# Two long scans a half block; the left factor's products summed on TensorE; chunk 0's two weighed halves of x summed on VectorE

**Profiler page.** One profiled execution on the slowest core, in us unless ns is written; L12 is line 12 of the kernel. 1 busy time (PEld: TensorE's weight loads), 2 busy tenths in 40 slices (PEclk: granted clock), 3 DMA queues, 4 the chain that ended last, 5 costly groups with the idle time before them and its releaser, 6 DMA issues.

```text
span 3292.6 us, 48294 instructions; the slowest of 8 cores (3242.0 to 3292.6 us)
## 1 busy us (share of the span) xinstructions
PE 2812.8 (85%) x16451; PEld 1392.3 (42%) x16451; DVE 1319.2 (40%) x2552; ACT 1081.5 (33%) x1977; POOL 1028.8 (31%) x1162
## 2 busy tenths in 40 slices
PE   1355798778998789999987899999999999987899
PEld 1244344434544344444443344444444444433454
DVE  4787155524343343411124444443434344432301
ACT  3423331331313322222144352525253535333220
POOL 3454363524525253524140120304040403023140
PEclk9666899989999899999999999999999999998899
DMA  9978586868668696755453434435454545343343
GB/s 133 168 124 152 154 226 186 219 183 229 196 160 234 187 245 166 240 158 201 165 183 126 154 116 144 176 132 187 145 178 144 180 141 179 130 157 87 87 138 134
DMA packets 170602, 546.65 MB, mean 166 GB/s; under 512 B 25244, under 2 KB 93116, under 8 KB 127804
## 3 DMA queue, kind: packets, MB, share of 16 engines
q1 hardware_dynamic: 114476, 498.21, 46.5%
q0 software_dynamic: 51152, 45.09, 11.0%
q10 hardware_dynamic: 4736, 0.26, 0.2%
HBM read 539.26 MB, written 96.14 MB: 193 GB/s over the span
## 4 chain that ended last, share of the span: by engine, by line
PE 71%; DMA 10%; DVE 7%; issue 5%; ACT 4%; POOL 2%; SPq 2%; DVEq 0%; ACTq 0%; POOLq 0%
PE bank L1292 25%; PE bank L1282 22%; PE bank L1302 6%; PE bank L1313 5%; PE bank L1323 4%; DMA trb<-sTr 3%; DMA W<-wup 3%; DMA xst<-xp 2%; DVE Gs L1643 1%; PE bank L1351 1%; PE bank L1273 1%; PE bank L1363 1%; PE bank L2190 1%; ACT HN L1449 1%; DVE Hm L1652 1%
## 5 line engine op out<-in xcount | busy, mean ns | idle before, releaser
L1282 PE MATMUL bank<-XT,W 128*128 128x512 bf16 x4096 | 962.9, 389 | 49.6 <-DMA W<-wup 23.2
L1292 PE MATMUL bank<-W,Hh 128*128 128x512 bf16 x4096 | 947.4, 385 | 1.2 <-DVE HNt L1700 1.0
L1878 POOL TENSOR_TENSOR Hh<-Hh 128x512 bf16<-128x512 bf16 x512 | 540.6, 1058 | 839.1 <-ACT Hh L1509 838.0
L1282 PEld LDWEIGHTS bank<-XT,W 128*128 128x128 bf16 x4096 | 393.3, 100 | 511.2 <-issue 108.7
L1292 PEld LDWEIGHTS bank<-W,Hh 128*128 128x128 bf16 x4096 | 391.3, 99 | 456.9 <-issue 42.1
L1509 ACT ACTIVATE Hh<-bank 128x512 bf16<-128x512 f32 x512 | 306.1, 598 | 770.6 <-PE bank L1282 769.0
L1755 DVE TENSOR_TENSOR scf<-bank,bias 128x512 f32<-128x512 f32 x248 | 160.4, 685 | 324.8 <-PE bank L1351 320.4
L1568 ACT ACTIVATE exb<-scf 128x512 bf16<-128x512 f32 x248 | 152.1, 628 | 259.7 <-DVE scf L1755 170.0
L1302 PE MATMUL bank<-W,XTg 128*128 128x512 bf16 x1024 | 229.0, 386 | 7.2 <-DVE HNt L1700 3.9
L1643 DVE TENSOR_TENSOR_SCAN Gs<-tA,Gs,rho 128x64 f32<-128x64 f32 x512 | 211.1, 475 | 0.0
L1802 POOL TENSOR_SCALAR rstd<-ssq 128x4 f32<-128x4 f32 x24 | 5.5, 228 | 627.3 <-ACT HNt L1494 626.5
(11 more groups left out here) (348 smaller groups left out, 2920.1 us busy)
## 6 DMA issues: line engine op xcount, KB each, us to landing
W<-wup SPq DMA_DIRECT2D x128, 1024.0 KB, 6.6
W<-wdn SPq DMA_DIRECT2D x128, 1024.0 KB, 5.3
W<-wglu SPq DMA_DIRECT2D x32, 1024.0 KB, 7.2
W<-wkvq SPq DMA_DIRECT2D x27, 1024.0 KB, 5.2
wyb<-sWy SPq DMA_DIRECT2D x48, 384.0 KB, 8.4
wup<-w_up POOLq DMA_DIRECT2D x16, 1024.0 KB, 14.9
wdn<-w_down POOLq DMA_DIRECT2D x16, 1024.0 KB, 12.7
R<-xp SPq DMA_DIRECT2D x8, 2048.0 KB, 16.2
```

The lines of the kernel that those rows point to most:

```text
L1282: ins = e.matmul(m.banks[b][:, 0:512], lhsT=W[:, kt, (ft % 4) * 128:(ft % 4 + 1) * 128], rhs=m.XT[:, kt, :], start=(kt == 0), stop=(kt == 7))
L1292: ins = e.matmul(m.banks[b][:, 0:512], lhsT=m.Hh[:, ft, r * 128:(r + 1) * 128], rhs=W[:, f, :], start=(ft == 0), stop=(ft == 31))
L1878: e.tensor_tensor(out=m.Hh[:, ft, :], in0=m.Hh[:, ft, :], in1=m.Hh[:, ft, :], op=ALU.mult).then_inc(*S["squared"].up((l, u, ft)))
```

**Old kernel.**

| | before |
|---|---|
| time, median of 3 runs | 3282.67 us (3279.46 to 3364.22) |
| profiled execution, its own time | 3294.16 us |
| span of its slowest core (cores 3242.0 to 3292.6) | 3292.6 us |
| PE, DVE, ACT, POOL busy | 85%, 40%, 33%, 31% |
| mean granted TensorE clock, by core | 0.936 to 0.942 |

**Computes.**

```python
def s5_mixer(u, h0_re, h0_im, a_re, a_im, log_dt, b_re, b_im, c_re, c_im, d_skip, w_glu):
    ...
    bu_re = jnp.einsum('blgc,gnc->blgn', uf, bb_re)
    bu_im = jnp.einsum('blgc,gnc->blgn', uf, bb_im)
    ...
    _, _, xr, xi = lax.associative_scan(_ssm_combine, (a_seq_re, a_seq_im, bu_re, bu_im), axis=1)
    y = (jnp.einsum('blgn,gcn->blgc', xr, c_re.astype(F32))
         - jnp.einsum('blgn,gcn->blgc', xi, c_im.astype(F32)))
    y = y.reshape(bsz, length, D_MODEL) + d_skip.astype(F32) * u.astype(F32)
    z = jax.nn.gelu(y).astype(u.dtype) @ w_glu
    ...
# layer 0: x + s5_mixer(rmsnorm(x)), then x + square(relu(rmsnorm(x) @ w_up)) @ w_down
# then one shared K|V projection; layer 1: window-128 attention over it, then the same kind of MLP
```

**Patch.** Three things. The scans: `tA` and `Gs` get 66 columns for each group and prompt, and one scan runs through all 4 groups of a prompt, 264 elements, where 4 scans of 64 ran; column 0 multiplies by 0 and column 1 adds the start state, and the multiplier is read from a tile `RT` that ScalarE fills anew for each half block. The left factor: GpSimd makes two products and no sum, in two tiles, and TensorE adds them in PSUM, in `w1` by a product with the identity where a transpose stood. In chunk 0 alone, the sum of `tA` and `tB` is made by VectorE. The steps `ut` and `y` that stood between scans now stand before or behind them. The state's end and start tiles share space otherwise than before.

```diff
@@ lay_out @@
-        self.tA = [sb("tA%d" % i, [128, 4, 2, 64], F32) for i in range(2)]
+        self.xin = [sb("tA%d" % i, [128, 2, 4, 66], F32) for i in range(2)]
+        self.tA = [t[:].rearrange("p s g k -> p g s k") for t in self.xin]
-        self.Gs = [sb("Gs%d" % i, [128, 4, 2, 65], F32) for i in range(2)]
+        self.run = [sb("Gs%d" % i, [128, 2, 4, 66], F32) for i in range(2)]
+        self.Gs = [t[:].rearrange("p s g k -> p g s k") for t in self.run]
+        self.RT = [sb("RT1", [128, 4, 66], F32)]
...
-        self.Lt2, self.R02 = [sb(n, [128, 4, 8, 16], F32) for n in ("Lt2", "R02")]
+        self.L2 = [[sb("L2", [128, 4, 8, 16], F32)]]
+        self.L2.append([sb("L2a", [128, 2, 8, 16], F32)])
...
+        self.L2[1].append(sb("L2b", [128, 2, 8, 16], F32))
@@ s5_steps @@
-        S += [("scan", g, 0, 0), ("scan", g, 0, 1)] + ([] if last else [("ut", g + 1)]) + [("scan", g, 0, 2), ("scan", g, 0, 3), ("m", g, 0)]
+        S += ([] if last else [("ut", g + 1)]) + [("scan", g, 0), ("m", g, 0)]
...
-            S += into(g + 1, 0) + ([("tabe", g + 2, 0)] if g % 8 < 6 else [])
-        S += [("scan", g, 1, 0), ("scan", g, 1, 1), ("y", g, 0)] + ([] if last else [("tabw", g + 1, 0)]) + [("scan", g, 1, 2), ("scan", g, 1, 3), ("m", g, 1)]
+            S += into(g + 1, 0) + [("rt", g + 1, 0)] + ([("tabe", g + 2, 0)] if g % 8 < 6 else [])
+        S += [("scan", g, 1), ("y", g, 0)] + ([] if last else [("tabw", g + 1, 0)]) + [("m", g, 1)]
@@ pe_w1 @@
-            ins = e.transpose(out=m.banks[b][:, q * 128:(q + 1) * 128], in_=m.Lt[h][:, q].rearrange("p t c -> p (t c)"), identity=m.identf[:])
+            out = m.banks[b][:, q * 128:(q + 1) * 128]
+            e.matmul(out, lhsT=m.Lt[h][:, q].rearrange("p t c -> p (t c)"), rhs=m.identf[:], start=True, stop=False)
+            ins = e.matmul(out, lhsT=self.left2(h, q), rhs=m.identf[:], start=False, stop=True)
@@ pe_w2 @@
-            ins = e.matmul(m.banks[b][:, q * 128:(q + 1) * 128], lhsT=m.Lt[h][:, q].rearrange("p t c -> p (t c)"), rhs=m.R0[h][:, q].rearrange("p t c -> p (t c)"), start=True, stop=True)
+            out, right = m.banks[b][:, q * 128:(q + 1) * 128], m.R0[h][:, q].rearrange("p t c -> p (t c)")
+            e.matmul(out, lhsT=m.Lt[h][:, q].rearrange("p t c -> p (t c)"), rhs=right, start=True, stop=False)
+            ins = e.matmul(out, lhsT=self.left2(h, q), rhs=right, start=False, stop=True)
@@ act_rt (new) @@
+        if g:
+            w.wait_ge(*S["scanned"].at((g - 1, h)))
+        e.copy(out=m.RT[h][:, :, 2:66], in_=ins_b(m.rho[:, gi:gi + 4], 2, 64)).then_inc(*S["rt_made"].up((g, h)))
@@ dve_x @@
-        e.tensor_tensor(out=m.tB[:] if k else m.tA[h][:], in0=xv, in1=ins_b(self.table("S" if k else "C", g, h), 2, 2), op=ALU.mult).then_inc(*S["x_weighed"].up((g, h, k)))
+        e.tensor_tensor(out=m.tB[:] if k else m.tA[h][:, :, :, 2:66], in0=xv, in1=ins_b(self.table("S" if k else "C", g, h), 2, 2), op=ALU.mult).then_inc(*S["x_weighed"].up((g, h, k)))
+        if k and g < 8:
+            xs = m.tA[h][:, :, :, 2:66]
+            w.wait_ge(*S["x_weighed"].last())
+            e.tensor_tensor(out=xs, in0=xs, in1=m.tB[:], op=ALU.add).then_inc(*S["x_added"].up((g, h)))
@@ dve_scan @@
+        G, x, rho = m.run[h], m.xin[h], m.RT[h][:].rearrange("p g k -> p (g k)")
         w.wait_ge(*S["x_begun"].at((g, h)))
+        w.wait_ge(*S["rt_made"].at((g, h)))
...
         for s in range(2):
-            e.tensor_tensor_scan(out=G[:, q, s, 1:65], data0=m.tA[h][:, q, s, :], data1=m.rho[:, gi:gi + 1].to_broadcast([128, 64]), initial=G[:, q, s, 0:1],
-                                 op0=ALU.add, op1=ALU.mult).then_inc(*S["scanned"].up((g, h, q)))
+            e.tensor_tensor_scan(out=G[:, s].rearrange("p g k -> p (g k)"), data0=x[:, s].rearrange("p g k -> p (g k)"), data1=rho, initial=m.mhalf[:, 0:1],
+                                 op0=ALU.add, op1=ALU.mult).then_inc(*S["scanned"].up((g, h)))
@@ pool_ml @@
-        e.tensor_tensor(out=m.Lt2[:], in0=ins_b(m.BC[1][:, gs, :], 2, 8), in1=ins_b(m.c2L[:, gs, :], 3, 16), op=ALU.mult).then_inc(*S["lt_made"].up())
-        w.wait_ge(*S["lt_made"].last())
-        e.tensor_tensor(out=Lt[:], in0=Lt[:], in1=m.Lt2[:], op=ALU.add).then_inc(*S["lt_made"].up((g, h)))
+        for i, t in enumerate(m.L2[h]):
+            part = slice(g * 8 + 4 * h + n * i, g * 8 + 4 * h + n * i + n)
+            e.tensor_tensor(out=t[:], in0=ins_b(m.BC[1][:, part, :], 2, 8), in1=ins_b(m.c2L[:, part, :], 3, 16), op=ALU.mult).then_inc(*S["lt_made"].up((g, h)))
@@ pool_xa @@
-        e.tensor_tensor(out=m.tA[h][:], in0=m.tA[h][:], in1=m.tB[:], op=ALU.add).then_inc(*S["x_summed"].up((g, h)))
+        if g >= 8:
+            xs = m.tA[h][:, :, :, 2:66]
+            e.tensor_tensor(out=xs, in0=xs, in1=m.tB[:], op=ALU.add).then_inc(*S["x_summed"].up((g, h)))
...
-        e.tensor_copy(out=m.Gs[h][:, :, :, 0], in_=m.H0[:, :, gi:gi + 4].rearrange("p s g -> p g s")).then_inc(*S["x_begun"].up((g, h)))
+        e.tensor_copy(out=m.tA[h][:, :, :, 1], in_=m.H0[:, :, gi:gi + 4].rearrange("p s g -> p g s")).then_inc(*S["x_begun"].up((g, h)))
```

More of the change, by code:

```diff
@@ L251, in lay_out @@
         self.yt = sb("yt", [128, 8, 128], F32)
-        self.H0, self.Gend, self.Hfin, self.Hpart = [sb(n, [128, 2, NG], F32) for n in ("H0", "Gend", "Hfin", "Hpart")]
-        self.Hre, self.Him = [sb(n, [64, 2, 64], F32) for n in ("Hre", "Him")]
+        self.H0, self.Gend, self.Hfin = [sb(n, [128, 2, NG], F32) for n in ("H0", "Gend", "Hfin")]
+        gs0 = self.run[0][0:64].rearrange("p s g k -> p (s g k)")
+        self.Hre, self.Him = [gs0[:, i * 128:(i + 1) * 128].rearrange("p (s g) -> p s g", s=2) for i in range(2)]
         self.ssqc = sb("ssqc", [128, 8], F32)
         self.rstdc = sb("rstdc", [128, 8], F32)
+        dead_mask = self.top
         self.mask2 = sb("mask2", [128, 128], F32)
+        self.ramp = sb("ramp", [128, 64], F32)
+        self.TH = sb("TH", [128, NG], F32)
+        self.quarter = sb("quarter", [128, 1], F32)
+        dead_ar = self.top
+        self.AR, self.AI, self.DT, self.XR = [sb(n, [128, NG], F32) for n in ("AR", "AI", "DT", "XR")]
         self.sgn = sb("sgn", [128, 1], F32)
[L259 to L262, removed]
+        self.A1i, self.Ht1, self.Ht2 = [sb(n, [128, NG], F32) for n in ("A1i", "Ht1", "Ht2")]
         dead_a2 = self.top
@@ L269, in lay_out @@
         self.sXT = self.nc.alloc_sbuf_tensor_at("sXT_l0", [128, 8, 64], BF16, offset=self.sb_base + dead_a2)
-        self.ssg = self.nc.alloc_sbuf_tensor_at("ssg_l0", [64, 256], F32, offset=self.sb_base + dead_ar)
+        self.ssg = self.nc.alloc_sbuf_tensor_at("ssg_l0", [64, 256], F32, offset=self.sb_base + dead_mask)
+        self.RT.insert(0, self.nc.alloc_sbuf_tensor_at("RT0", [128, 4, 66], F32, offset=self.sb_base + dead_ar))
         self.top = mark
@@ L274, in lay_out @@
         self.R0 = [sb("R0", [128, 4, 8, 16], F32) for i in range(2)]
-        self.Lt2, self.R02 = [sb(n, [128, 4, 8, 16], F32) for n in ("Lt2", "R02")]
+        self.L2 = [[sb("L2", [128, 4, 8, 16], F32)]]
+        self.R02 = sb("R02", [128, 4, 8, 16], F32)
         ta0 = dict(W1=sb("W1a", [128, 8, 192], BF16))
+        self.L2.append([sb("L2a", [128, 2, 8, 16], F32)])
         assert self.top <= mark + 16384, self.top - mark
@@ L890, in s5_steps @@
             S += [("tabe", g, 0), ("tabe", g, 1), ("tabt", g, 0), ("tabt", g, 1), ("tabw", g, 0), ("tabw", g, 1)]
-            S += [("ut", g)] + into(g, 0) + [("tabe", g + 1, 0)] + into(g, 1) + [("tabe", g + 1, 1)]
+            S += [("ut", g), ("rt", g, 0), ("rt", g, 1)] + into(g, 0) + [("tabe", g + 1, 0)] + into(g, 1) + [("tabe", g + 1, 1)]
         S += ([] if first else [("y", g - 1, 1), ("tabw", g, 1)]) + ([] if last else [("tabt", g + 1, 0), ("tabt", g + 1, 1)])
-        S += [("scan", g, 0, 0), ("scan", g, 0, 1)] + ([] if last else [("ut", g + 1)]) + [("scan", g, 0, 2), ("scan", g, 0, 3), ("m", g, 0)]
+        S += ([] if last else [("ut", g + 1)]) + [("scan", g, 0), ("m", g, 0)]
         S += ([] if first else [("ge", g - 1)]) + [("du", g)]
         if not last:
-            S += into(g + 1, 0) + ([("tabe", g + 2, 0)] if g % 8 < 6 else [])
-        S += [("scan", g, 1, 0), ("scan", g, 1, 1), ("y", g, 0)] + ([] if last else [("tabw", g + 1, 0)]) + [("scan", g, 1, 2), ("scan", g, 1, 3), ("m", g, 1)]
+            S += into(g + 1, 0) + [("rt", g + 1, 0)] + ([("tabe", g + 2, 0)] if g % 8 < 6 else [])
+        S += [("scan", g, 1), ("y", g, 0)] + ([] if last else [("tabw", g + 1, 0)]) + [("m", g, 1)]
         if not last:
-            S += into(g + 1, 1) + ([("tabe", g + 2, 1)] if g % 8 < 6 else [])
+            S += into(g + 1, 1) + [("rt", g + 1, 1)] + ([("tabe", g + 2, 1)] if g % 8 < 6 else [])
         return S
@@ L1179, in trig_ready, with left2 @@
         w.wait_ge(*(self.S["tt_loaded%d" % (g % 2 * 2 + h)].at(g) if g >= 8 else self.S["trig_made"].at(g // 2)))
+    def left2(self, h, q):
+        t = self.m.L2[h]
```

(68 more changed lines are left out.)

**Predicted.** VectorE was taken to bound chunk 0 and TensorE the rest. From 3282.7 us, 5 for chunk 0 and 8 for chunks 1 to 3 were taken off: 3270 us, range 3240 to 3305.

**After the run.** Run time went down by 1.0%.

| | before | changed |
|---|---|---|
| time of the runs that compare | 3279.46, 3282.67, 3284.84 us | 3248.36, 3249.04 us |
| ratio, 95% interval | | 0.990 (0.9877 to 0.9923) |
| the same on another chip, later | | 0.9895 (0.9861 to 0.993) |
| profiled execution, its own time | 3294.16 us | 3249.04 us |
| span of its slowest core | 3292.6 us | 3247.5 us |

A forecast was written before the change was run, and what follows sets the result against it.

The forecast's parts named there:

- Scans: VectorE, chunk 0: two scans of 264 elements take 1.4 us where eight of 64 take 2.1, saving 11 us over 16 halves.
- The sum moved to VectorE cancels the scans' gain: Chunk 0: VectorE's added sum of tA and tB costs 16 x 0.69 = 11 us, as much as the long scans save.
- VectorE's stalls shrink by 15 to 25 us: Chunk 0: GpSimd loses 21.4 us of tA sums and about as much for Lt, so VectorE stalls 15 to 25 us less.
- TensorE's doubled fp32 products cost 10 to 15 us: Chunk 0: w1 and w2 add about 63 us of TensorE work; most fits its idle time, 10 to 15 us charged.
- Chunk 0 gains about 5 us: Net of chunk 0's scans, moved sum, smaller VectorE stalls and added TensorE work: about 5 us gained.
- Chunks 1 to 3 credit 8 us: Behind chunk 0, shorter scans save some 34 us of VectorE's time, of which 8 are credited to TensorE's waits.
- The way to the other side: Chunk 0: TensorE's clock stays near 0.65, doubled products bound it, 3 to 5 us more a block: 3312 us; over 2% slower 0.03.

**Why the prediction held, and which steps of it did not.**

The kernel was forecast at 3270 us (3240 to 3305), and its times are 3248.4 and 3249.0 us, 0.990 of before. The side and the range were right; the gain was 33 us, not 13. That the time lies in the range is owed to the range's width: both terms of the sum were too small, 5 us for chunk 0 where 10 arrived at the first MLP matmul, and 8 for chunks 1 to 3 where it was 21; another 5 came behind them.

**The main cause.** It is twofold, in halves of about one size, and the first half was no term of the forecast's sum: the order of the step list. In the change the scans of a half block follow one another, and u's transposes and y stand before or behind them. This order alone, on the kernel before with its short scans and GpSimd's sums, took 0.9946 of before (0.9918 to 0.9974). The second half is the three parts that the forecast did price. With the old order they took 0.9984 (0.9934 to 1.0033), not told apart from before; but that is the slowest core's time. The mean over the eight cores fell by 15 us with the order alone, by 15 us with the parts alone (3256.9 to 3241.7 and 3241.8 us), and by 30 us in the changed kernel. What the order adds to it is that the slowest core lags less behind the mean: 15 us with the order alone, 29 with the parts alone, 20 before. Why the slowest core lags so with the parts and the old order is open.

**Where the order pays.** Only in chunks 1 to 3 it gave 0.996 (0.9937 to 0.9984), only in chunk 0 0.9994 (0.9969 to 1.002). In the mean over the cores the two are alike, 4 and 5 us, so the difference is one of the slowest core. By stage the order and the parts do not simply add, as far as one profile of each kernel shows. At the first MLP matmul the parts alone were 16 us ahead of before, the order alone 12.5 and both together 10. From there to the last GLU matmul the parts alone lost 1.5 us, the order alone won 3.5 and both together 21.

**Scans.** Forecast: two long ones take 1.4 us instead of 2.1, 11 us over chunk 0. The pair took 1.42 us. From 100 to 320 us VectorE's scans took 24.6 us, and 35.0 with short scans in the otherwise same kernel: 10 us, as forecast. The kernel before had 48.4, as some of its scans stood still beside GpSimd (four showed 2.13 us instead of 1.06). With short scans the first GLU matmul came 6.8 us later and the kernel took 0.9921 of before where the changed one took 0.990; the intervals overlap.

**The sum moved to VectorE cancels the scans' gain.** 16 additions took 15.6 us, not 11, since some still ran beside GpSimd. With them on GpSimd again, VectorE was no less busy (157.2 us against 155.9), as its right factor took 51.1 us instead of 38.0, and the first GLU matmul came 3 us later. The move costs next to nothing, but because GpSimd's relief pays for it.

**VectorE's stalls shrink by 15 to 25 us.** The products into Hm alone went from 48.9 to 22.3 us. The reason given, a lighter GpSimd, is half of it: with the old order and the lighter GpSimd they took 32.7, and with the new order and all of GpSimd's work the same 22.3. For the right factor it is the lighter GpSimd that counts: 57.2 us with the new order alone, 38.0 in the changed kernel.

**TensorE's doubled fp32 products cost 10 to 15 us.** The work was sized at 63 us and was 30: w1 went from 14.1 to 40.4 us and w2 from 25.6 to 30.0. What the forecast left out is the clock. Before, these products ran nearly all at a granted clock of 0.50 (1.2 GHz); doubled, a good part of them ran at 1.00 (2.4 GHz), and with GpSimd summing again w2's groups were back at 0.50 to 0.69. Sixteen instructions take 3.75 us at the lower level and 2.0 at the upper, where eight had taken 2.05 before. At the lower level throughout, the 26 groups of sixteen would have taken 26 x 3.75 = 98 us by my estimate, 58 more than before, near the forecast. With GpSimd summing again, TensorE's work from 100 to 320 us was 118.8 instead of 151.1 us. The price was no cost at all: the first GLU matmul then came 1.8 us later, not earlier. The work fits the time in which TensorE waited for the left factor, 82.9 us before and 47.3 after, as the forecast had said of "most" of it.

**Chunk 0 gains about 5 us.** It gained 26 up to the first GLU matmul. Of these 15 were gone at the first MLP matmul. The DMA engines, 0.84 busy in chunk 0 before, were 1.00 busy, and GpSimd waited 19.0 us for the residual rows instead of 13.4. TensorE stopped once for 5.9 us, and over the eight cores for 10.6 us in the mean against 1.1; the granted clock of that stage was 0.69 instead of 0.81 on the slowest core. That the transfers cause all of the 15 us is read from the traces; no run took traffic away. A chunk 0 that is 16 us shorter by the order alone left a time that can't be told from before, and a mean core 5 us earlier.

**Chunks 1 to 3 credit 8 us.** This is the term that was missized most: 21 us, from 1172 to 1151 us for the stage, as TensorE's waits between 380 and 1500 us fell from 114 to 93 us a core. It was taken from VectorE's busy time in the scans alone. With short scans there 8 of these 21 us of waits came back, so the scans' credit was near; the rest came only with the parts and the new order together. The largest fall is in the wait of y's matmuls for a PSUM bank that VectorE frees, 24.8 to 15.3 us. It does not explain the order's gain by itself: with the order alone it fell to 18.9, a new wait of 8.2 us for the bank of step y came, and the total still fell by 11.

**The way to the other side**, TensorE's clock near 0.65 with the doubled products as chunk 0's bound, did not come: the granted clock rose to 0.70, and while six of w2's 13 groups ran it was 1.00.

**What stays open.** No single part carries the parts' half: with one of them undone the kernels took 0.991 to 0.992. The start state's new place in the scan's input was in every kernel with the parts and was not tried alone. Nor was it tried whether the order pays by the place of y and u among the scans or by the shorter lists, which are spread over the large matmuls in other proportions.

**What to carry to other kernels.**

When a change merges instructions, it also changes the list by which every engine takes its work; price that too, since here it was worth as much as the three intended parts together. Test it by itself: the new order with the old instructions, and the old order with the new ones. Look at the mean over the cores beside the slowest one; a gain of 15 us in the mean could not be seen in the slowest core's time. Do not add up the busy times of groups whose matmuls overlap; here that made 64 us out of 30. Price added matmuls at both levels of the clock, since more of them can raise it: twice the instructions of w2 took 30.0 us instead of 25.6. And a stage ahead of the bound one won 26 us here and passed on only 10, while the DMA engines beside it went from 0.84 to 1.00 busy.

**What the runs showed of the hardware.**

VectorE waits through more than one GpSimd instruction. In the kernel before, the product into Hm began at 242.36 us, showed 4.60 us and so ended at 246.96. GpSimd in order of time beside it (start us, duration us, what):

```profile
242.21 2.18 POOL L1865 TENSOR_TENSOR du<-HN,Dv 128x1024 f32<-128x1024 bf16 x1
244.30 1.10 POOL L1828 TENSOR_TENSOR Lt<-Ba,rr 128x512 f32<-128x512 f32 x1
245.31 1.09 POOL L1829 TENSOR_TENSOR Lt<-Bb,c2L 128x512 f32<-128x512 f32 x1
246.54 1.53 POOL L1831 TENSOR_TENSOR Lt<-Lt,Lt 128x512 f32<-128x512 f32 x1
```

Such a product takes 0.69 us undisturbed, so it ran from about 246.3: it passed three instructions and came in at the one gap, 246.40 to 246.54, where GpSimd waited for its own result. In the kernel before with the new order a product of the right factor that began at 232.50 showed 2.94 us; GpSimd issued a transfer from 231.98 to 232.80, and its products ran from 232.78 to 234.88 with the next gap up to 235.02. VectorE's instructions that read PSUM showed 0.68 us throughout, beside GpSimd too.

The Trainium skill says in "SBUF — State Buffer", section "SBUF: two separate sides", that VectorE with two SBUF inputs and a GpSimd instruction that reads SBUF contend for one pair of ports: whoever starts first has it for the whole instruction, and the other blocks. The trace agrees that it is no sharing: the next product into Hm began at 246.88 and ended at 248.62, about one undisturbed product behind the end of GpSimd's sum (248.07). It shows in addition that the blocked VectorE waited for three instructions on end, not for one.
